# Key halves of the decay levels of a recurrent mixer: from VectorE to GpSimd

## The diff under test

GpSimd makes the key half of every level: the difference mid - B and, after ScalarE's exponential, the product with K, also those of the last step between the blocks. DVE keeps the query half, the masked copies and all else. The semaphores are split accordingly: `diff` into `qdiff` and `kdiff`, `qk` into `qready` and `kready`. The operations, their sizes and the buffers are the same.

```diff
-            names = {"hg": "lbdiff lbexp sig clamp qsilu logf scan diff exp qk level taken off o sq sums rs done gate prod",
+            names = {"hg": "lbdiff lbexp sig clamp qsilu logf scan qdiff kdiff exp qready kready level taken off o sq sums rs done gate prod",
...
@@ -557,6 +557,37 @@
 
         @block.gpsimd
         def _(pool):
+            def hg(i):
+
+                m = own[i]
+                L = len(LEVELS)
+
+                def side(v, l):
+                    return v.rearrange("p (n a w) -> p n a w", a=2, w=LEVELS[l] if l < L else P)
+
+                def diffs(l):
+                    if l >= 2:
+                        pool.wait_ge(m["level"], l)
+                    B = side(HG_FLAT_B, l)
+                    _, n, _, w = B.shape
+                    mid = B[:, :, 0, w - 1:w].broadcast_to([P, n, w])
+                    nc.gpsimd.tensor_tensor(side(HG_D[l % 2], l)[:, :, 0, :], mid, B[:, :, 0, :],
+                                            ALU.subtract).then_inc(m["kdiff"], 1)
+
+                def decayed(l):
+                    pool.wait_ge(m["exp"], 2 * l + 2)
+                    D = side(HG_D[l % 2], l)[:, :, 0, :]
+                    nc.gpsimd.tensor_tensor(D, D, side(HG_FLAT_K, l)[:, :, 0, :], ALU.mult).then_inc(m["kready"], 1)
+                pool.wait_ge(m["scan"], 16)
+                diffs(0)
+                pool.wait_ge(m["kready"], 1)
+                decayed(0)
+                diffs(1)
+                for l in range(1, L + 1):
+                    decayed(l)
+                    if l < L:
+                        diffs(l + 1)
+
             pool.wait_ge(x_loaded, 32)
             pool.dma_start(common[:], c_common).then_inc(consts_loaded, 16)
             pool.wait_ge(consts_loaded, 16)
@@ -564,7 +595,9 @@
             pool.dma_start(LEVELS_IN, c_levels).then_inc(consts_loaded, 16)
             seen = 0
             for i, (kind, layer) in enumerate(phases):
-                if kind == "ple":
+                if kind == "hg":
+                    hg(i)
+                elif kind == "ple":
 
                     pool.wait_ge(x_updated, KC * i)
                     pool.dma_start(PLE_P, p_t[layer]).then_inc(p_loaded, 16)
@@ -723,7 +756,7 @@
                 pe.wait_ge(bank_read, e0 + 12 + 4)
 
                 pe.wait_ge(m["qsilu"], 4)
-                pe.wait_ge(m["qk"], 1)
+                pe.wait_ge(m["kready"], 1)
                 for g in range(16):
                     h, b = g // 2, g % 2
                     last = nc.tensor.matmul(ps[:, g // 4, (g % 4) * P:(g % 4 + 1) * P],
@@ -731,7 +764,8 @@
                                             start=True, stop=True)
                 last.then_inc(m["level"], 1)
                 for l in range(len(LEVELS)):
-                    pe.wait_ge(m["qk"], l + 2)
+                    pe.wait_ge(m["qready"], l + 1)
+                    pe.wait_ge(m["kready"], l + 2)
                     if l >= 1:
                         pe.wait_ge(m["taken"], l)
                     D = HG_D[l % 2]
@@ -1116,8 +1151,8 @@
                 def decays(l):
 
                     D = HG_D[l % 2].rearrange("p (n a w) -> p n a w", a=2, w=LEVELS[l])
-                    for a in (1, 0):
-                        act.wait_ge(m["diff"], 2 * l + 2 - a)
+                    for a, side in ((1, "qdiff"), (0, "kdiff")):
+                        act.wait_ge(m[side], l + 1)
                         nc.scalar.activation(D[:, :, a, :], D[:, :, a, :], ACT.Exp).then_inc(m["exp"], 1)
                 for u in range(8, 12):
                     high(n0 + u + SPLIT)
@@ -1138,7 +1173,7 @@
                     decays(l)
                 l = len(LEVELS)
                 D = HG_D[l % 2].rearrange("p (h a w) -> p h a w", a=2, w=P)
-                act.wait_ge(m["diff"], 2 * l + 1)
+                act.wait_ge(m["kdiff"], l + 1)
                 nc.scalar.activation(D[:, :, 1, :], HG_B[:, :, P:T], ACT.Exp).then_inc(m["exp"], 1)
                 nc.scalar.activation(D[:, :, 0, :], D[:, :, 0, :], ACT.Exp).then_inc(m["exp"], 1)
                 act.wait_ge(m["level"], l + 2)
@@ -1597,7 +1632,7 @@
                     for c in (2 * u, 2 * u + 1):
                         ins = V.tensor_scalar(HG_K[:, c], HG_K[:, c], tiny[:, c:c + 1], None, ALU.mult)
                     if u == 3:
-                        ins.then_inc(m["qk"], 1)
+                        ins.then_inc(m["kready"], 1)
                     if u:
                         low(n0 + u + SPLIT)
 
@@ -1620,25 +1655,19 @@
                     if l >= 2:
                         dve.wait_ge(m["level"], l)
                     if l == L:
-                        D = HG_D[l % 2].rearrange("p (h a w) -> p h a w", a=2, w=P)
-                        V.tensor_tensor(D[:, :, 0, :], HG_B[:, :, P - 1:P].broadcast_to([P, HG_HEADS, P]),
-                                        HG_B[:, :, 0:P], ALU.subtract).then_inc(m["diff"], 1)
                         return
                     w = LEVELS[l]
                     D = HG_D[l % 2].rearrange("p (n a w) -> p n a w", a=2, w=w)
                     B = HG_FLAT_B.rearrange("p (n a w) -> p n a w", a=2, w=w)
                     mid = B[:, :, 0, w - 1:w].broadcast_to([P, UNIT // (2 * w), w])
-                    V.tensor_tensor(D[:, :, 1, :], B[:, :, 1, :], mid, ALU.subtract).then_inc(m["diff"], 1)
-                    V.tensor_tensor(D[:, :, 0, :], mid, B[:, :, 0, :], ALU.subtract).then_inc(m["diff"], 1)
+                    V.tensor_tensor(D[:, :, 1, :], B[:, :, 1, :], mid, ALU.subtract).then_inc(m["qdiff"], 1)
 
                 def decayed(l):
                     w = LEVELS[l] if l < L else P
                     v = "p (n a w) -> p n a w"
-                    D, Q, K = (t.rearrange(v, a=2, w=w) for t in (HG_D[l % 2], HG_FLAT_Q, HG_FLAT_K))
+                    D, Q = (t.rearrange(v, a=2, w=w) for t in (HG_D[l % 2], HG_FLAT_Q))
                     dve.wait_ge(m["exp"], 2 * l + 1)
-                    V.tensor_tensor(D[:, :, 1, :], D[:, :, 1, :], Q[:, :, 1, :], ALU.mult)
-                    dve.wait_ge(m["exp"], 2 * l + 2)
-                    V.tensor_tensor(D[:, :, 0, :], D[:, :, 0, :], K[:, :, 0, :], ALU.mult).then_inc(m["qk"], 1)
+                    V.tensor_tensor(D[:, :, 1, :], D[:, :, 1, :], Q[:, :, 1, :], ALU.mult).then_inc(m["qready"], 1)
 
                 def take(s):
 
```

## The computation

```python
def hgrn2_mixer(x, lb, w_in, g_norm, w_out):
    q, f, i, og = jnp.split(x @ w_in, 4, axis=-1)
    q = jax.nn.silu(q)
    log_f = jnp.logaddexp(jnp.log(lb), jnp.log1p(-lb) + jax.nn.log_sigmoid(f))
    k = (1.0 - lb) * jax.nn.sigmoid(-f)
    ...  # 8 heads of 128, chunks of 64 tokens; b is the running sum of log_f
    diff = b[:, :, :, None, :] - b[:, :, None, :, :]
    decay = jnp.exp(jnp.where(causal[:, :, None], diff, -jnp.inf))
    A = jnp.einsum('bhtk,bhsk,bhtsk->bhts', q_, k_, decay)
    o_intra = jnp.einsum('bhts,bhsv->bhtv', A, v_)
    ...
    return (rmsnorm(o, g_norm) * jax.nn.silu(og)) @ w_out
```

## The kernel as it stood

| | before |
|---|---|
| time, median of 3 runs (lowest to highest) | 2755.66 us (2755.02 to 2757.35) |
| profiled execution: its time / its span | 2755.64 us / 2753.8 us |
| PE busy | 2623.4 us (95%) |
| DVE busy | 1814.1 us (66%) |
| ACT (ScalarE) busy | 1251.1 us (45%) |
| POOL (GpSimd) busy | 5.2 us, 13 instructions |
| mean granted clock of PE, share of full speed | 0.983 |
| stretch 279 to 327 us (levels of the first mixer): busy PE / DVE / ACT / POOL | 37.33 / 45.44 / 20.98 / 0.00 us of 48 |

### One profiled run, no edit

The page is one execution under the profiler, slowest core; times in us unless marked ns, Lnnn a source line. Parts: engine busy times, 40 slices in busy tenths (PEclk is TensorE's granted clock), DMA queues, the critical chain, the costliest instruction groups (busy, mean ns, idle before and its releaser), DMA issues.

```text
span 2753.8 us, 49774 instructions
## 1 busy us (share of the span) xinstructions
PE 2623.4 (95%) x21152; PEld 2562.4 (93%) x21152; DVE 1814.1 (66%) x2256; ACT 1251.1 (45%) x1323; POOL 5.2 (0%) x13
## 2 busy tenths in 40 slices
PE   8999899999999999999969999999899999799997
PEld 8999899999998999999959999999799998688897
DVE  6557876586566755765676568556976577566565
ACT  4346554444344544544454345446454355332443
POOL 0000000000000000000000000000000000000000
PEclk9999999999999999999989999999999999999999
DMA  7555045545552555455415544544245544133251
GB/s 286 181 181 180 32 172 198 181 155 186 182 181 93 188 183 183 153 199 183 167 50 184 181 179 150 196 182 153 92 159 182 183 174 178 57 112 138 79 184 45
DMA packets 60204, 435.51 MB, mean 158 GB/s; under 512 B 6720, under 2 KB 6848, under 8 KB 7584
## 3 DMA queue, kind: packets, MB, share of 16 engines
q1 hardware_dynamic: 59184, 429.05, 43.2%
q0 software_dynamic: 880, 4.39, 0.4%
HBM read 432.37 MB, written 1.05 MB: 157 GB/s over the span
## 4 chain that ended last, share of the span: by engine, by line
PE 84%; DVE 12%; ACT 2%; issue 1%; DMA 0%; ACTq 0%; DVEq 0%
PE ps L608 56%; PE ps L635 18%; PE ps L621 4%; DVE w_lo L1365 2%; ACT w_hi L1012 1%; PE ps L868 1%; DVE xg_lo L1410 1%; DVE xg_hi L1407 1%; PE ps L848 1%; PE ps L858 1%; DVE x L1471 1%; DVE scratch L1641 1%; DVE scratch L1797 1%; DVE scratch L1653 1%; DVE scratch L1631 1%
## 5 line engine op out<-in xcount | busy, mean ns | idle before, releaser
L1365 DVE TENSOR_TENSOR w_lo<-raw,w_hi 128x2048 fp32r<-128x2048 f32 x407 | 932.1, 2291 | 504.7 <-ACT w_hi L1012 503.9
L608 PE MATMUL ps<-xg_hi,w_hi 128*128 128x256 f32 x4240 | 1212.6, 286 | 29.4 <-DVE xg_lo L1410 24.9
L608 PE MATMUL ps<-xg_hi,w_lo 128*128 128x256 f32 x4240 | 1201.2, 283 | 0.0
L608 PE MATMUL ps<-xg_lo,w_hi 128*128 128x256 f32 x4240 | 1201.1, 283 | 0.0
L1012 ACT CAST w_hi<-raw 128x2048 fp32r<-128x2048 f32 x407 | 772.4, 1898 | 491.4 <-PE ps L635 247.9
L608 PEld LDWEIGHTS ps<-xg_hi,w_hi 128*128 128x128 f32 x4240 | 808.2, 191 | 38.6 <-issue 23.6
L608 PEld LDWEIGHTS ps<-xg_hi,w_lo 128*128 128x128 f32 x4240 | 808.4, 191 | 2.9 <-issue 2.4
L608 PEld LDWEIGHTS ps<-xg_lo,w_hi 128*128 128x128 f32 x4240 | 808.2, 191 | 0.0
L635 PE MATMUL ps<-mo_hi,w_hi 128*128 128x256 f32 x1568 | 445.1, 284 | 3.7 <-DVE xg_hi L1407 3.7
L635 PE MATMUL ps<-mo_hi,w_lo 128*128 128x256 f32 x1568 | 443.9, 283 | 0.0
L635 PE MATMUL ps<-mo_lo,w_hi 128*128 128x256 f32 x1568 | 443.8, 283 | 0.0
(11 more groups left out here) (262 smaller groups left out, 2298.9 us busy)
## 6 DMA issues: line engine op xcount, KB each, us to landing
raw<-weights_dram SPq DMA_DIRECT2D x407, 1024.0 KB, 4.8
x<-x_t_dram SPq DMA_DIRECT2D x1, 1024.0 KB, 7.5
scratch<-p_t_dram POOLq DMA_DIRECT2D x4, 256.0 KB, 3.1
scratch<-mem_t_dram POOLq DMA_DIRECT2D x1, 1024.0 KB, 6.5
scratch<-c_second_dram POOLq DMA_DIRECT2D x1, 1024.0 KB, 5.2
out_dram<-x SPq DMA_DIRECT2D x2, 512.0 KB, 2.6
common<-c_common_dram POOLq DMA_DIRECT2D x1, 640.0 KB, 9.0
scratch<-c_levels_dram POOLq DMA_DIRECT2D x1, 448.0 KB, 7.7
```

The lines of the kernel that those rows point to most:

```text
L608: last = nc.tensor.matmul(bank(e)[:, half * T:(half + 1) * T], l, r, start=(k == 0 and j == 0 and half == 0), stop=(k == KC - 1 and j == 2 ...
L1365: V.tensor_tensor(w_lo[:, m % SPLIT, :], raw[:, m % RAW, :], w_hi[:, m % SPLIT, :].bitcast(F32), ALU.subtract).then_inc(weights_split, 1)
```

## A guess before measuring

DVE was taken to bound the decay levels; the new GpSimd chain would make each mixer 3 us worse without turns or 10 with them, 6 to 20 us over two mixers. Forecast 2771 us, range 2757 to 2785.

## Measured

Change in run time: +0.59%.

With the key halves on GpSimd the kernel takes 2771.23 us (median of 4 runs, 2768.41 to 2776.08) against 2755.34 us before on the same chip: ratio 1.0059, 95% interval 1.0047 to 1.0070. It became slower, by about 16 us.

The account below looks back on a forecast made before the run.

Parts of the forecast that it names:

- the one with turns: Decay levels: two-input DVE operations and GpSimd's alternate, DVE's query difference joins the chain; 7.3 us a level, 10 us worse per mixer.
- the case without turns: Decay levels, no interference, GpSimd at 2.44 us per operation: 6.1 us a level, 3 us worse per mixer.
- what bounds the levels: Decay levels 1 to 7: DVE has no gap between products, 33.4 us in all, 5.6 us a level.
- upper bound: GpSimd's key difference and key product: at most twice DVE's 1.22 us, so 2.44 us each, charged twice a level.
- the start: Start of the mixer's pipeline: loses about as much as the last level saves by having no query difference (-1).
- The other possible outcome in the prediction: Decay levels: GpSimd works beside DVE at about 1.22 us; 26 us instead of 33.4, about 2740 us; faster had chance 0.06.

## Looking back

### Why the prediction of a loss held, and which of its terms were off

The main cause of the measured loss (2755.3 to 2771.2 us, ratio 1.0059, interval 1.0047 to 1.0070) is that GpSimd's tensor operations and DVE's operations with two SBUF inputs take turns. With DVE's query operations changed to read one SBUF input, at the same 1.22 us each (the subtraction of mid and the product with Q left out), the changed kernel took 2753.1 us; the same replacement in the kernel before took 2755.2 us, which cannot be told from the kernel before (2756.7 us when measured again beside these runs). So without the turns the move would have cost nothing, and with them it costs about 18 us. The profiled executions show it in the two mixers themselves:

| kernel | first mixer, us | second mixer, us |
|---|---|---|
| before | 52.2 | 52.2 |
| key halves on GpSimd | 64.0 | 62.1 |
| the same, DVE's query operations with one SBUF input | 52.8 | 52.0 |
| before, with the same replacement | 53.7 | 52.1 |
| only the key differences on GpSimd | 57.3 | 60.6 |
| only the key products on GpSimd | 57.6 | 57.8 |

Each figure is from one execution; outside the mixers, where the code is the same, these executions differ from the one before by -5.0 to +6.5 us.

The prediction was 2771 us, and the likelier of its two cases was the one with turns. That it met the median to within 1 us is luck: 2771 lies between its two cases (6 and 20 us worse), and the case without turns came out otherwise.

- The prediction began with what bounds the levels: DVE, without a gap, 5.6 us a level. Relieving it was therefore worth something only if the key half came back no later than before. After the change DVE is off the chain of waits in levels 2 to 6; the chain is GpSimd's difference, ScalarE's exponential, GpSimd's product, in that order, as foretold, and in the first mixer TensorE starts each of these levels 0.1 us after GpSimd's product ends.
- It took 2.44 us as an upper bound for each GpSimd operation, for want of a row. Measured without holds: 1.89 us for the difference, whose one input is a broadcast column, 2.36 us for the product, and 2.82 us for the products of the two narrowest levels, which the bound did not cover. The Trainium skill, GPSIMD Engine Reference, section 3.1, has 4497 ns for 2048 elements, an estimated 2.25 us for 1024; the products here lie above that, the differences below, and the measurements decide.
- It said that without interference six levels would take 36.5 us instead of 33.4. With one-input query operations they took 36.3 us in the first mixer. The agreement is partly luck: GpSimd was faster than assumed there, but TensorE, at a lowered clock, filled the gap (5.45 us for the matmuls of a level instead of 3.7).
- From that it had concluded 6 us worse without turns. This missed: with one-input query operations the mixers took 0.6 us more and 0.2 less than before. The step at fault is the start: the key product of level 1 was then done 7.6 us after the start of the mixer instead of 9.9, because GpSimd and DVE prepare levels 0 and 1 side by side. That gain offsets the slower levels; the prediction had booked a loss there instead. The whole kernel was 3.5 us below the kernel before (ratio 0.9984), but not by the mixers: why the rest was shorter is not shown.
- With turns it expected 7.3 us a level and 10 us per mixer: one query difference of 1.22 us in the chain at each level. Measured 6.8 us a level in the first mixer, with 1.0 us of hold at five of the six differences of levels 2 to 7 and another 1.0, 0.3 and 0.3 us at three products. The profiled mixers took 11.9 and 9.9 us more, and that this is near 10 is again partly luck: levels 2 to 7 cost 7.6 and 8.4 us more than before, where 7.3 us a level would have made it 10.4, and the start cost 1.6 and 1.5 us, with holds already there. Of the 11.9, 2.7 us are a low clock of TensorE behind the last level (0.61), which the kernel before with one-input query operations on DVE also showed (0.76) and which is not shown to come from the change.

The other possible outcome in the prediction, GpSimd working beside DVE at 1.22 us for about 2740 us, fell on both counts: the shortest GpSimd operation took 1.89 us, and they did not run beside DVE's two-input operations. With only the differences moved the kernel still took 2770.4 us (ratio 1.0048), with only the products moved 2767.2 us (1.0033): either half alone brings most of the loss. In the first mixer of these runs either alone meets DVE's two-input operations at nearly every level, but the chain there also passes through matmuls of 5.45 us at a lowered clock, and the two shares are not separated.

The Trainium skill, SBUF — State Buffer, "Who interferes with whom", states this rule: a DVE instruction with two SBUF inputs contends with a GpSimd instruction that reads SBUF, one with at most one SBUF input, outside DVE's 2-port performance modes, does not, and the engine that issues later waits. By that rule the one-input replacement must free both engines; the traces agree (GpSimd's difference at a median of 2.87 us beside two-input operations, 1.90 beside one-input ones).

### What to carry to other kernels

Before moving elementwise work to GpSimd to relieve DVE, count what DVE does at the same time with two SBUF operands: in these runs such operations and GpSimd's ran one after the other. Here two operations on DVE and two on GpSimd took 6.4 us a level at best (289.66 to 296.04 us for level 2), where DVE alone made all four in 4.6 us. In a trace the sign is a fixed instruction whose duration varies (1.21 to 3.83 us here) while it shows no wait ahead of it: add up busy time per instruction, not per engine. Here the work on GpSimd was free of holds only beside DVE operations that read at most one SBUF operand, and even there it cost nothing rather than saved anything (mixers of 52.8 and 52.0 us against 52.2). Taking half of the work off GpSimd did not avoid the loss.

### What the runs showed of the hardware that was not expected

- GpSimd's time for 128 x 1024 elements was not one number: 1.89 us for a subtraction with a broadcast column as one input, 2.36 us for a product in place of two full inputs, 2.82 us for the same product in groups of 2 and 1 elements with gaps of the same size. Whether the broadcast, the operation or the writing in place makes the first two differ was not separated.
- An operation that is held is booked as busy: DVE's held ones read 1.7 to 3.8 us instead of 1.2. GpSimd's 87 us of new busy time contain 17 us of waiting (87.2 us after against 70.0 us for the same 32 operations with one-input query operations).
- TensorE's clock fell within the levels in several kernels, the one before included (0.78 in 310 to 321 us of the first mixer there, 0.83 to 0.86 in 288 to 310 us in the changed kernel with one-input query operations), in each case with TensorE idle between the levels; a level's 16 matmuls then take up to 5.45 us instead of 3.7. Idle time between the levels is not enough to bring it about: in the second mixer of the kernel before, with the same work, the clock stayed at 1.00. With one-input query operations the chain already passes through these matmuls, so TensorE is close to being the next limit.
